# Transformer block with mixture of experts: x turned before the first modulation, shift and scale as columns

## The diff under test

x is loaded first. VectorE multiplies it by the reciprocal root mean square alone, and TensorE turns the result (`x_hat`) into PSUM. Of the modulations 0 and 1, VectorE sums the first page each as before, and TensorE takes the second page as matmuls of one column each, with the page as the stationary operand and `c_act` as the moving one; b_ada enters by one matmul. Both are summed in one PSUM bank, so that shift and scale stand there as columns. ScalarE and VectorE apply them, half of `hT` each, while they copy the turned x out of PSUM, and q's first matmuls wait for one block of `hT` each. The second page of scale is loaded as two halves. Modulations 4 and 5 move from the projections to the attention heads; the shift and scale of the second norm that the router needs are formed as columns too, in place of the transposes at L1153. The small loads of the start go to ScalarE's queue.

```diff
-PAGES = [("dve", "ada", 0, 0), ("dve", "ada", 0, 1), ("dve", "ada", 1, 0), ("dve", "ada", 1, 1)]
-PAGES += [("pe", "q", 0, 0)]
-for _n, _name in enumerate(("k", "v", "vv", "u")):
-    PAGES += [("pe", _name, 0, 0), ("dve", "ada", _n + 2, 0), ("dve", "ada", _n + 2, 1)]
-PAGES += [("pe", "gate", _n, 0) for _n in range(4)]
+PAGES = [("dve", "ada", 0, 0), ("col", "ada", 0, 1), ("dve", "ada", 1, 0), ("col", "ada", 1, 1)]
+PAGES += [("pe", "q", 0, 0), ("pe", "k", 0, 0), ("dve", "ada", 2, 0), ("pe", "v", 0, 0), ("dve", "ada", 2, 1)]
+PAGES += [("pe", "vv", 0, 0), ("dve", "ada", 3, 0), ("pe", "u", 0, 0), ("dve", "ada", 3, 1)]
+for _n in range(4):
+    PAGES += [("pe", "gate", _n, 0), ("dve", "ada", 4 + _n // 2, _n % 2)]
 PAGES += [("pe", "ba", 0, 0), ("pe", "bb", 0, 0), ("pe", "wo", 0, 0), ("pe", "wo", 1, 0)]
...
-        acc = part(at5, 2 * D).rearrange("p (b d) -> p b d", b=2)
+        x_hat = part(at5, TT * D).rearrange("p (t d) -> p t d", t=TT)
...
+        acc = h_sb
...
             def small_loads(n):
                 if n == 0:
-                    sp.dma_start(brow[:, P - 1:BW], rel_rev[0]).then_inc(s_brow, 16)
-                    sp.dma_start(cb_rows[0:KD, :], c.rearrange("a (k p) -> (a k) p", p=P)).then_inc(s_c, 16)
-                    sp.dma_start(cb_rows[KD:3 * KD, :], b_gate.rearrange("a (k p) -> (a k) p", p=P)).then_inc(s_c, 16)
-                    sp.dma_start(bm, b_ada.rearrange("a (n d) -> (a n) d", d=D)).then_inc(s_bm, 16)
-                if n == 4:
                     sp.dma_start(x_sb, x_v).then_inc(s_x, 16)
-                    sp.dma_start(scale, g_pre_mix[0:1, :].to_broadcast([P, D])).then_inc(s_gain[0], 16)
...
+                if n == 3:
+                    sp.dma_start(page(n)[:, 0:2 * D].rearrange("p (k n) -> p k n", k=2),
+                                 src[:, 0:2, :]).then_inc(s_split, 16)
+                    sp.dma_start(page(n)[:, 2 * D:4 * D].rearrange("p (k n) -> p k n", k=2),
+                                 src[:, 2:4, :]).then_inc(s_page[n], 16)
+                    continue
...
-            pool.wait_ge(s_h, TT)
-            pool.dma_start(scale, g_pre_ffn[0:1, :].to_broadcast([P, D])).then_inc(s_gain[2], 16)
-            pool.wait_ge(s_projev, 12)
+            pool.wait_ge(s_projev, 8)
...
+            for n, rows in enumerate((c, b_gate[:, 0:D], b_gate[:, D:2 * D], g_pre_mix, g_pre_ffn)):
+                act.dma_start(cb_rows[n * KD:(n + 1) * KD, :],
+                              rows.rearrange("a (k p) -> (a k) p", p=P)).then_inc(s_c, 16)
+            act.dma_start(brow[:, P - 1:BW], rel_rev[0]).then_inc(s_brow, 16)
+            act.dma_start(mod_rows, b_ada[:, 0:2 * D].rearrange("a (k p) -> (a k) p", p=P)).then_inc(s_modrows, 16)
+            for half in range(2):
+                act.dma_start(bm[half], b_ada.rearrange("a (n h d) -> h (a n) d", h=2, d=512)[half]).then_inc(s_bm, 16)
             a.activation(c_sig, c_col, ACT.Sigmoid).then_inc(s_csig, 1)
+            a.preload_act_table(ACT.Sqrt)
...
+                if b == 3:
+                    act.wait_ge(s_mixcol, 1)
+                    for k in range(KD // 2):
+                        a.activation(hT[:, k, :], xT_bank(k), ACT.Identity, scale=mix_scale[:, k:k + 1],
+                                     bias=mix_shift[:, k:k + 1]).then_inc(s_hTa, 1)
                 evac(bias[:, 2 * b:2 * b + 2, :].rearrange("p h k -> p (h k)"), ACT.Copy)
-            for t in range(TT):
-                for q in range(2):
-                    act.wait_ge(s_proj, bank + 1)
-                    a.copy(hT[:, 4 * q:4 * q + 4, t * P:(t + 1) * P],
-                           pp[:, bank % 4, :].rearrange("p (k t) -> p k t", k=4)).then_inc(s_projev, 1)
-                    bank += 1
...
+            def evac_col(col):
+                nonlocal bank
+                act.wait_ge(s_proj, bank + 1)
+                a.copy(col, pp[:, bank % 4, 0:KD]).then_inc(s_projev, 1)
+                bank += 1
             for t in range(TT):
                 evac(vv[:, t, :], ACT.Gelu)
             for b in range(2):
                 evac(heads(ybT, b), ACT.Gelu)
-            for col in (scale_col, shift_col):
-                for q in range(2):
-                    act.wait_ge(s_proj, bank + 1)
-                    a.copy(col[:, 4 * q:4 * q + 4],
-                           pp[:, bank % 4, :].rearrange("p (k t) -> p k t", k=4)[:, :, 0]).then_inc(s_projev, 1)
-                    bank += 1
+            evac_col(shift_col)
+            act.wait_ge(s_adasum, 4)
+            a.copy(shift, po[:, 0:2, :].rearrange("p b n -> p (b n)")).then_inc(s_mod_a, 1)
...
+                if h == 6:
+                    evac_col(scale_col)
...
+            def page_sum(n, half, ks):
+                pg = page_of("ada", n, half)
+                page_landed(dve, pg)
+                for k in ks:
+                    kk = 4 * half + k
+                    if kk == 0:
+                        link(v.tensor_scalar(acc[:, n % 2, :], page_k(pg, k), c_act[:, kk:kk + 1], None, ALU.mult))
+                        for h in range(2 if n >= 2 else 0):
+                            rows, cols = slice(32 * h, 32 * h + NMOD), slice(512 * h, 512 * h + 512)
+                            ins = v.scalar_tensor_tensor(out=acc[rows, n % 2, cols], in0=bm[h],
+                                                         scalar=ident[rows, 32 * h + n:32 * h + n + 1],
+                                                         in1=acc[rows, n % 2, cols], op0=ALU.mult, op1=ALU.add)
+                        if n >= 2:
+                            link(ins)
+                        continue
+                    ins = v.scalar_tensor_tensor(out=acc[:, n % 2, :], in0=page_k(pg, k), scalar=c_act[:, kk:kk + 1],
+                                                 in1=acc[:, n % 2, :], op0=ALU.mult, op1=ALU.add)
+                    if k < 3:
+                        link(ins)
+                    else:
+                        ins.then_inc(s_dve_page, 1)
+                        dve.wait_ge(s_dve_page, consumed(pg)[1])
...
-            modulation(0)
-            modulation(1)
             dve.wait_ge(s_ssx, 1)
             link(v.reciprocal(rstd[:, 0:2], rms[:, 0:2]))
-            dve.wait_ge(s_adasum, 2)
-            dve.wait_ge(s_gain[0], 16)
-            v.scalar_tensor_tensor(out=scale, in0=flat2(mod_bank(1)), scalar=1.0, in1=scale,
-                                   op0=ALU.add, op1=ALU.mult).then_inc(s_scale, 1)
-            dve.wait_ge(s_scale, 1)
-            dve.wait_ge(s_mod_a, 1)
-            for t in range(TT):
-                link(v.scalar_tensor_tensor(out=h_sb[:, t, :], in0=x_sb[:, t, :], scalar=rstd[:, t:t + 1], in1=scale,
-                                            op0=ALU.mult, op1=ALU.mult))
-                v.tensor_tensor(h_sb[:, t, :], h_sb[:, t, :], shift, ALU.add).then_inc(s_h, 1)
+            for t in range(TT):
+                v.tensor_scalar(x_hat[:, t, :], x_sb[:, t, :], rstd[:, t:t + 1], None, ALU.mult).then_inc(s_xhat, 1)
+            page_sum(0, 0, range(4))
+            page_sum(1, 0, range(4))
+            dve.wait_ge(s_col_page, 2)
+            v.scalar_tensor_tensor(out=mix_scale, in0=pp[:, 3, KD:2 * KD], scalar=1.0, in1=mix_gain,
+                                   op0=ALU.add, op1=ALU.mult)
+            v.tensor_copy(mix_shift, pp[:, 3, 0:KD]).then_inc(s_mixcol, 1)
+            dve.wait_ge(s_mixcol, 1)
+            dve.wait_ge(s_xT, 1)
+            for k in range(KD // 2, KD):
+                v.tensor_scalar(hT[:, k, :], xT_bank(k), mix_scale[:, k:k + 1], mix_shift[:, k:k + 1],
+                                ALU.mult, ALU.add).then_inc(s_hTv, 1)
             modulation(2)
             dve.wait_ge(s_adasum, 3)
             dve.wait_ge(s_gain[1], 16)
             v.tensor_tensor(gain1, gain1, flat2(mod_bank(2)), ALU.mult).then_inc(s_mod_v, 1)
             modulation(3)
-            modulation(4)
-            dve.wait_ge(s_adasum, 5)
-            dve.wait_ge(s_gain[2], 16)
-            v.scalar_tensor_tensor(out=scale, in0=flat2(mod_bank(4)), scalar=1.0, in1=scale,
-                                   op0=ALU.add, op1=ALU.mult).then_inc(s_mod_v, 1)
-            modulation(5)
-            dve.wait_ge(s_adasum, 6)
-            dve.wait_ge(s_gain[3], 16)
-            v.tensor_tensor(gain2[:], gain2[:], flat2(mod_bank(5)), ALU.mult).then_inc(s_mod_v, 1)
-            dve.wait_ge(s_projev, 18)
+            dve.wait_ge(s_projev, 14)
...
                 if h >= 2 and h % 2 == 0:
                     heads_out(h // 2 - 1)
+                n, half = 4 + h // 4, h // 2 % 2
+                if h % 4 == 0:
+                    dve.wait_ge(s_adasum, n - 1)
+                page_sum(n, half, range(2 * (h % 2), 2 * (h % 2) + 2))
             heads_out(KA - 1)
+            dve.wait_ge(s_wr, 32)
+            dve.wait_ge(s_projev, 24)
+            link(v.scalar_tensor_tensor(out=scale_col, in0=scale_col, scalar=1.0, in1=ffn_gain, op0=ALU.add, op1=ALU.mult))
+            def over_experts(col):
```

(197 more changed lines are left out.)

6 lines of the change are left out of this document (removed).

## The program it belongs to

```python
c_act = jax.nn.silu(c)
mod = (c_act @ w_ada + b_ada)[:, None, :]                 # w_ada: 1024 x 6144
sh1, sc1, gt1, sh2, sc2, gt2 = jnp.split(mod, 6, axis=-1)
h = rmsnorm(x, g_pre_mix) * (1 + sc1) + sh1               # x: 256 x 1024
q, k, v, z = split(h @ w_in)                              # 5 parts of 512 columns
y_a = chunk_attention(q, k, v, rel_bias)                  # 8 heads of 64
y_b = spatial_gating(z, ...)
g_a, g_b = split(jax.nn.sigmoid(h @ w_gate + b_gate))
merged = g_a * (y_a @ w_branch_a) + g_b * (y_b @ w_branch_b)
x = x + gt1 * rmsnorm(merged @ w_out, g_post_mix)
h = rmsnorm(x, g_pre_ffn) * (1 + sc2) + sh2
y = moe_ffn(h, ...)           # top 4 of 32 experts, 12 MB of weights each
x = x + gt2 * rmsnorm(y, g_post_ffn)
```

## Where the time went without the edit

| what | value |
|---|---|
| median time of 3 runs | 1228.23 us (1228.02 to 1228.73) |
| profiled execution: time, span | 1230.46 us, 1228.7 us |
| TensorE (PE) busy over the span | 1032.2 us (84%) |
| VectorE (DVE) busy | 292.4 us (24%) |
| DMA moved over the span | 465.42 MB, mean 379 GB/s |
| 0 to 25 us: PE busy, DVE busy, DMA share | 3.70 us, 12.75 us, 0.88 |
| 25 to 50 us: PE busy, DVE busy, DMA share | 13.74 us, 15.98 us, 1.05 |
| 175 to 200 us: PE busy, DMA share | 25.00 us, 0.00 |
| 225 to 250 us: PE busy, DMA share | 25.00 us, 1.01 |
| 325 to 1229 us: PE busy, DMA share | 757.99 of 904.00 us, 0.97 |

### Its profile

The page is one execution under the profiler, slowest core; times in us unless marked ns, Lnnn a source line. Parts: engine busy times, 40 slices in busy tenths (PEclk is TensorE's granted clock), DMA queues, the critical chain, the costliest instruction groups (busy, mean ns, idle before and its releaser), DMA issues.

```text
span 1228.7 us, 21400 instructions
## 1 busy us (share of the span) xinstructions
PE 1032.2 (84%) x8279; PEld 502.3 (41%) x8280; DVE 292.4 (24%) x786; ACT 185.9 (15%) x459; POOL 31.7 (3%) x55
## 2 busy tenths in 40 slices
PE   2699999986785999978997998889888978696866
PEld 1565888743343333423432433333334333232333
DVE  5646522142121111212121212111211121111112
ACT  0311345040110101101110111011111111010102
POOL 1000100230000000000000000000000000000000
PEclk9799999997798999989998999899989999898988
DMA  9979730978999979999999999999999999999996
GB/s 351 384 260 402 293 138 7 406 311 329 424 426 426 426 298 377 426 426 389 426 422 424 393 425 424 424 388 426 425 425 382 425 425 425 425 426 425 426 425 267
DMA packets 60001, 465.42 MB, mean 379 GB/s; under 512 B 5343, under 2 KB 7431, under 8 KB 27085
## 3 DMA queue, kind: packets, MB, share of 16 engines
q1 hardware_dynamic: 59212, 462.50, 91.3%
q0 software_dynamic: 480, 1.59, 0.4%
q10 hardware_dynamic: 288, 1.05, 0.2%
HBM read 463.01 MB, written 2.11 MB: 379 GB/s over the span
## 4 chain that ended last, share of the span: by engine, by line
PE 53%; DMA 37%; DVE 3%; issue 3%; ACT 1%; POOL 1%; DVEq 0%; SPq 0%; ACTq 0%; POOLq 0%
DMA arena<-in_w_down_dram 34%; PE pp L1398 15%; PE pp L1426 15%; PE pp L1195 4%; PE pp L1117 4%; DMA arena<-in_w_ada_dram 3%; PE po L1343 3%; PE pp L1362 2%; PE pp L1208 2%; PE po L1260 2%; DVE arena L757 1%; PE pp L1371 1%; PE pp L1384 1%; PE pp L1377 1%; PE po L1075 1%
## 5 line engine op out<-in xcount | busy, mean ns | idle before, releaser
L1398 PE MATMUL pp<-arena,work 128*32 128x256 f32 (+1 forms) x3840 | 375.1, 447 | 20.3 <-ACT work L674 20.3
L1426 PE MATMUL pp<-arena,work 128*32 128x256 f32 (+1 forms) x1920 | 209.2, 486 | 92.0 <-DMA arena<-in_w_down_dram 92.0
L1398 PEld LDWEIGHTS pp<-arena,work 128*32 128x32 f32 (+1 forms) x3840 | 161.3, 118 | 218.2 <-issue 128.2
L1426 PEld LDWEIGHTS pp<-arena,work 128*32 128x32 f32 (+1 forms) x1920 | 81.3, 130 | 200.6 <-DMA arena<-in_w_down_dram 104.3
L979 DVE TENSOR_SCALAR work<-pp 128x128 f32<-128x128 f32 (+1 forms) x74 | 25.3, 342 | 377.0 <-PE pp L1398 377.0
L1362 PE MATMUL pp<-h_sb,work 128*32 128x256 f32 (+1 forms) x480 | 60.5, 461 | 36.0 <-issue 31.3
L973 DVE COPY work<-pp 128x256 f32<-128x256 f32 (+1 forms) x37 | 19.4, 526 | 283.5 <-PE pp L1362 283.5
L677 ACT ACTIVATE work<-work 128x128 f32<-128x128 f32 (+1 forms) x74 | 25.9, 350 | 380.2 <-DVE work L979 380.2
L1343 PE MATMUL po<-work 64*128 64x512 f32 x304 | 75.5, 615 | 1.2 <-ACT work L693 1.2
L1195 PE MATMUL pp<-arena 128*128 128x256 f32 x256 | 57.4, 383 | 0.0
L757 DVE SCALAR_TENSOR_TENSOR arena<-arena,small 128x1024 f32<-128x1024 f32 x42 | 54.0, 1285 | 10.2 <-DMA arena<-in_w_ada_dram 8.7
(11 more groups left out here) (208 smaller groups left out, 675.1 us busy)
## 6 DMA issues: line engine op xcount, KB each, us to landing
arena<-in_w_gate_up_dram SPq DMA_DIRECT2D x128, 2048.0 KB, 26.0
arena<-in_w_down_dram SPq DMA_DIRECT2D x64, 2048.0 KB, 24.2
arena<-in_w_ada_dram SPq DMA_DIRECT2D x12, 2048.0 KB, 12.6
arena<-in_w_in_dram SPq DMA_DIRECT2D x5, 2048.0 KB, 15.7
arena<-in_w_gate_dram SPq DMA_DIRECT2D x4, 2048.0 KB, 14.3
arena<-in_w_out_dram SPq DMA_DIRECT2D x2, 2048.0 KB, 10.0
arena<-in_w_branch_a_dram SPq DMA_DIRECT2D x1, 2048.0 KB, 18.6
arena<-in_w_branch_b_dram SPq DMA_DIRECT2D x1, 2048.0 KB, 17.4
```

Source lines behind the costliest of these rows:

```text
L1398: mm = t_.matmul(pp[j * m:(j + 1) * m, UP[hh], 0:w].rearrange("p (s f) -> p s f", s=2), hgT[:, at:at + m], gu_w[slot][:, k, :, r * PAIR:(r ...
L1426: mm = t_.matmul(pp[j * m:(j + 1) * m, UP[0], 0:w], actT[:, at:at + m], wd[:, j * w:(j + 1) * w], start=(n == 0), stop=(n == KD - 1))
```

## A guess before measuring

TensorE was taken to bound the kernel until about 260 us and streamed expert weights after 325 us, with the start's gain reaching the end. 1228.2 - 12.3 (earlier q) - 1 (clock) + 1 (late zeroing) = 1216 us, range 1211 to 1223.

## Measured

The edit cost 0.54% of the run time.

| | before | changed |
|---|---|---|
| median time | 1228.41 us (4 runs, 1228.02 to 1228.73) | 1235.65 us (4 runs, 1233.37 to 1237.91) |
| ratio, 95% interval | | 1.0054, 1.0040 to 1.0068 |
| profiled execution: time, span | 1230.46, 1228.7 us | 1233.37, 1231.1 us |
| PE busy; DVE busy | 1032.2; 292.4 us | 1053.5; 276.1 us |
| q's first matmul | 47.80 us | 52.96 us |

A forecast was written before the change was run, and what follows sets the result against it.

The forecast's parts named there:

- The step that failed: Start, behind the last modulation page: 16 one-column matmuls at 0.25 us each, 4 us, before q can start.
- The bias matmul behind the products: Start, after the last modulation page's products: one bias matmul of 0.9 us before q.
- 35.5 estimated: q's first matmul: starts at about 35.5 us instead of 47.8, 12.3 us earlier; q's page lands near 35.
- The working behind the 30: Page loads: 12.6 MB by 31.2 us; at that rate the change's 10.5 MB bring the last modulation page at about 30.
- The serial stretch of 12.8 us: Start, 34.97 to 47.80 us behind VectorE's last page sum: serial work that the change takes nearly all away.
- a shift of the start reaches the end: Whole kernel: expert weights start when earlier stages free buffers, so the start's gain of 12.3 us should reach the end.
- a busier TensorE ahead of q: q page's 64 matmuls, 16.46 us against k's 13.83 at half clock: a busier TensorE may give back about 1 us.
- Two passes of VectorE per head: Attention heads: moved modulations cost VectorE 2.6 us a head, hidden where it idled 6.58 us for the next scores.
- 1 us was charged: Zeroing that releases the output weights: comes some 5 us later in its stage, within slack; 1 us charged.
- The strongest way that was named for a slower kernel: Head loop: page sums delay each softmax, TensorE waits their full 2.6 us; time ends near 1237 us.
- The chance of 0.04 for slower: Whole kernel: chance 0.04 of slower, beside 0.91 for faster by over 0.2% and 0.05 for within 0.2%.
- the rest of the sum: Whole kernel: the forecast's terms on 1228.2 us, 12.3 off for q's start, 1 off for clock, 1 added for zeroing.

The follow-up runs named there:

- the late part alone: Kernel before plus the change's page order, head modulations, branch sums, router columns and small-load queue; shift, scale, x, h as before: 1226.77 us, ratio 0.9976.
- the other six traces: Traces of all runs other than the one with the products left out; their q starts anywhere from 41.2 to 80.6 us.

## Looking back

### Why the prediction was wrong

The forecast was 1216 us, 12 us under the 1228.4 us of before; measured were 1235.65 us, 7.2 us over it.

**The main cause** is the work that the change puts on TensorE ahead of q: 64 products of one column each, with the second pages of shift and scale as the stationary operand. They are 128 matmul records, two for each float32 product, and took 10.34 + 4.20 + 6.84 = 21.4 us in series. With the transposes of x (3.67 us), the column sums (2 x 3.41 us) and three bias matmuls (4.58 us) TensorE was busy without a gap from 14.03 to 50.5 us, and q started at 52.96 us instead of 47.80. With those two pages summed by VectorE as before, the last of them loaded in one piece, and all else of the change kept, q started at 41.21 us and the kernel took 1223.8 us, 6.0 us under before beside it. With the products done twice q started 24.3 us later than in the unaltered change on the same chip, and the time was 24.0 us longer.

**The step that failed** is the one that named what stands between the last modulation page, expected at 30 us, and q: "16 one-column matmuls, at the slow clock's 0.25 us each of the transposes 4 us". It failed in two ways. First, only the work behind the last page was summed; the other 48 products and the sums and transposes were taken to fit in while pages landed. They do not: where VectorE waits for the last page it was there at 30.2 us, but at 30 us TensorE in the changed kernel was still at the column sums of shift, with 20.5 us of work to do before the last product ended. The chain had moved from the pages to the engine. Second, the price was of a transpose, which is one record; a float32 product is two, 0.21 us each at half clock, so the last 16 took 6.84 us and not 4. The trace of before had it, with 256 gate records for 128 matmuls; q's 64 records there, which the prediction calls 64 matmuls, are 32. The bias matmul behind the products was mis-sized in the same way: 0.9 us were expected, and its two records took 2.08 us at half clock. The arithmetic that was not done is 64 products and 16 column sums, 160 records at 0.2 us, 32 us of a start that was to end in 35.

**What held.** The pages came when estimated: with VectorE summing all four the last modulation page landed at 30.2 us (30 estimated), and with the products left out q's page landed at 35.8 us and q started at 35.87 (35.5 estimated). The working behind the 30 is not right, so this agreement is in part luck: it put x behind five pages, 12.6 MB by 31.2 us, by which rate the 10.5 MB of the change would have landed at 26 us. In before x is issued behind four pages, and 352 GB/s over these 31.2 us are 11.0 MB. The serial stretch of 12.8 us from VectorE's last sum to q shrank to 5.6 us in the kernel where VectorE sums all four pages (35.62 to 41.21 us). That a shift of the start reaches the end held as well: 24.3 us at q became 24.1 at the first expert and 24.0 in the time.

**The clock.** About 1 us was credited for a busier TensorE ahead of q. q's 64 records did take 15.20 us instead of 16.46. But from 22 to 26 us the granted clock was 0.50, the 1.2 GHz level, while TensorE was busy for 4.00 of 4.00 us with one-column products; it rose to the upper level at about 35 us, during the bias matmuls of 512 columns, and fell again within the next products. So 32 records took 4.20 us right behind the bias matmuls and 6.84 us at half clock; at the upper level's pace, 28 records in 3.00 us or 0.107 us each, all 128 would have taken 13.7 us instead of 21.4 (an estimate). The Trainium skill, page "TensorE: Matmul & The Clock Gate", Part 1, says that the gate is set by how busy the array has recently been; by its table of two states a busy engine is at 2.4 GHz. This trace does not bear that out for one-column matmuls, which the profile books as busy.

**The late part.** Two passes of VectorE per head were called hidden, because VectorE idled 6.58 us for the next scores. They were hidden, but with less room than that: VectorE idles so long before every other head only, and 0.96 us before the others. There it now starts its scores late, with no idle time before them, and TensorE still goes from gate group to gate group in 9.23 us. With the late part alone, and the start made as before, q started 3.95 us earlier and the first expert 3.1 us earlier; the kernel took 1226.8 us, 3.1 us under before. From the end of q's records to the first expert it is 214.86 us there and in the changed kernel, and 214.49 us in before, so the late part costs about 0.4 us up to the experts, where 1 us was charged. The strongest way that was named for a slower kernel, page sums that delay each softmax by 2.6 us, did not occur; that its 1237 us is close to the 1235.65 us measured is chance.

The chance of 0.04 for slower was far too small: the step on which all rested, TensorE's work from x to q, was never added up. In the first trace of the change q is 5.2 us later, in an execution 5.0 us over before's median; in a second trace of the same kernel q is 8.5 us later, in an execution 7.9 us over before's median beside it. There the first 64 records took 13.44 us instead of 10.34, at the pace of half clock from their start.

Left open: what the change would bring with the products free. The run without them started q at 35.87 us and the output projection 12.0 us ahead of before, but its missing half of shift and scale changed the router's choices, and with them the experts' part: its 1229.4 us can't be compared. In the other six traces the way from the output projection to the end of the span is the same within 2 us, 992.6 to 994.5 us, and set behind the 222.16 us at which that run starts it, the kernel would take about 1217 to 1219 us (an estimate, with the 2.3 us by which the changed kernel's time exceeds its span). So what failed is the step above, and no run speaks against the rest of the sum. Why the first products run at the upper level in one trace and at half in another is open too.

### What to carry to other kernels

Before work is moved to an engine that "idles", add up everything that it must do in series up to the moment wanted, in the records of the profile (a float32 matmul is two) and at the clock level of such work, and set that sum beside the landing of the data; the larger of the two is the start. A matrix times vector product with the matrix as the stationary operand costs a load of 128 columns for each column of result: here 0.11 us a record at the upper clock and 0.21 us at half. A part left out in an experiment should not change what later branches on data, or the end of the run can't be compared.

### What the runs showed of the hardware

- In an unbroken chain of one-column float32 products the clock of TensorE fell to its lower level and stayed there: 28 records in 3 us at a granted clock of 1.00, then, from about 21.5 us, 20 to 21 in 4 us at 0.50, with no gap in between. With the products done twice the granted clock was 0.50 from 22 to 42 us, with TensorE busy throughout. Groups of 64 and 128 records took 10.34 and 23.99 us.
- In one trace of six the clock also fell for a few us (0.63 on average from 175.4 to 180 us) right behind 16 one-column records among the heads, and the gate group behind them took 8.70 us instead of 7.01.
- A one-column record with a stationary operand of 128 columns took 3.00 / 28 = 0.107 us at the upper level and 6.84 / 32 = 0.214 us at the lower; the weight loads filled the time as well (busy 4.00 of 4.00 us from 18 and from 22 us). The Trainium skill, page "TensorE: Matmul & The Clock Gate", section "LDWEIGHTS (loading the stationary operand)", gives columns / 1.2 ns, which is 107 ns for 128 columns. The trace agrees at the upper level; at the lower the record takes twice that.
- How much of such a chain runs at the upper pace differs between executions: two of the changed kernel are 3.3 us apart at q and 3.7 us at the end.
